# Linear attention: the reciprocal root of the output norm taken as a root on ScalarE and a reciprocal on VectorE

## The chip, the core and the metric

The kernel runs on one core of one Trainium2 chip. The metric is the device time of one execution in microseconds (us). A core has five engines that work through their own queues in order and wait for one another by semaphores: TensorE (PE, with its weight loads as PEld), VectorE (DVE), ScalarE (ACT), GpSimd (POOL) and SyncE (SP), whose queue issues most of the DMA transfers.

## The reference

The program is a backbone of two layers over 1024 latent tokens and 256 context tokens, each with 1024 features, in float32. Layer 0 mixes by a short gated convolution beside a bidirectional gated linear attention; layer 1 by a recurrence beside a spatial gate; each layer then applies an expert-choice mixture of 16 experts. The change is in the linear attention of layer 0, which has 4 heads of 128 value features and works on chunks of 64 tokens. Its readout normalises each head's output over its 128 features and multiplies it by a gate:

```python
def gla_readout(o, g, norm_g):
    bsz, heads, length, dv = o.shape
    o = o * lax.rsqrt(jnp.mean(o * o, axis=-1, keepdims=True) + NORM_EPS)
    o = o.transpose(0, 2, 1, 3).reshape(bsz, length, heads * dv)
    return (o * norm_g.astype(jnp.float32) * jax.nn.silu(g.astype(jnp.float32))).astype(g.dtype)
```

What the change touches is the factor `rsqrt(mean(o*o) + eps)`.

## The kernel before, in words

Features lie on the 128 partitions, tokens along the free dimension. The linear attention stage is written by hand for each engine: `pe_gla`, `act_gla` and `dve_gla`. All three run two passes, p = 0 and 1, each over a pair of heads. A pass has three parts. First the decayed keys are transposed on PE (L648) and copied by ACT (L1050). Then the states are summed over 20 chunks in both directions: PE forms the updates (L662), DVE adds (L1102, L1106), ACT scales the state that enters each chunk (L1058). Last come five groups, g = 0 to 4, of 256 tokens each; n = 5p + g counts them. The change is in this last part.

For one group the steps are these. PE forms the scores (L680), DVE masks them (`mask_scores`, four predicated copies, L1119), PE forms the outputs in PSUM banks 6 and 7 (`outputs`, L696 and L704). ACT squares them (`squares`, L1068). DVE multiplies the outputs by the norm's weight and the gate and writes them to `cat` (`gated`, L1132, two instructions). PE sums the squares over the partitions with a matrix of ones (`means`, L714, two passes of one matmul), which leaves the same sum on all partitions. ACT takes the reciprocal root of the mean: a logarithm of sum/128 + eps (L1077), then an exponential of -0.5 times that (L1078), both 128x512 and into the buffer `RS[n % 2]`. DVE multiplies `cat` by it (`scaled`, L1143).

The order of each engine within a pass is fixed by the code. PE: scores(0), then for each g: scores(g+1), means(g-1), outputs(g); at the end means(4) and a wait until all five groups are scaled (L724), before the next pass or the projection begins. ACT: for each g: the root of g-1, then the squares of g; at the end the root of 4. DVE: mask(0), then for each g: mask(g+1), scaled(g-1), gated(g); at the end scaled(4). The waits that tie them: outputs(g) waits until the scores of g are masked and gated(g-1) is done, since gated reads the banks that outputs writes; gated(g) waits for the squares of g; scaled(g) waits for the root of g.

`own.do(...)` issues an instruction and makes the same engine wait until it has ended. An ACT function needs its table; a load of a table shows as ACT_TABLE_LOAD ahead of the function's line. After the second pass DVE makes the gate matrices (`dve_gates`, L1170), ACT rounds the output weights (`act_weights_high`, L1193), and the projection of `pe_wout` follows (L766 to L768), for which `scaled` of all ten groups must be done. In SP's queue the loads of the residual tiles wait for the same (L1330).

Other roots in the kernel, of the row norms (L802), use Sqrt on ACT with a DVE reciprocal of one column behind it (L889); DVE has further small reciprocals at L1253, L1903 and L2046.

Of the kernel before, what the change touches and what calls it, by code (L numbers as in the profile page):

```python
# [9 lines left out]
ACT = mybir.ActivationFunctionType  # L10
AXX = mybir.AxisListType.X

P = 128
# [43 lines left out]
def build(nc, I, out):  # L57

    ctx = ExitStack()
    with ctx:  # L60
        def sem(name):
            return ctx.enter_context(nc.semaphore(name))

        def sb(name, words, dt=F32):
            return ctx.enter_context(nc.sbuf_tensor(name, [P, words], dt))
# [32 lines left out]
        epsc = sb("epsc", 1)  # L98
# [61 lines left out]
        RS = [R_W[:, 9216 + 512 * i:9216 + 512 * (i + 1)] for i in range(2)]  # L160
# [37 lines left out]
        ps = ctx.enter_context(nc.psum_tensor("ps", [P, 8, BANK], F32))  # L198
# [134 lines left out]
        outputs_done = sem("outputs_done")  # L333
        outputs_squared = sem("outputs_squared")
        square_means_done = sem("square_means_done")
        recip_roots_done = sem("recip_roots_done")
        outputs_scaled = sem("outputs_scaled")
        wout_loaded = sems("wout_loaded0 wout_loaded1")
        wout_high_done = sem("wout_high_done")
# [294 lines left out]
        def pe_gla(pe):  # L634
            pe.wait_ge(constants_made, N_CONST)
            for p in range(2):

                pe.wait_ge(keys_decayed, p + 1)
                for g in range(5):
                    n = 5 * p + g  # L640
# [67 lines left out]
                def means(g):  # L708

                    n = 5 * p + g  # L710
                    pe.wait_ge(outputs_squared, n + 1)
                    if g >= 2:
                        pe.wait_ge(recip_roots_done, n - 1)
                    pe.matmul(ps[:, n % 2, :], ones[:, :], SQ[n % 2], start=True, stop=True).then_inc(square_means_done, 1)  # L714

                scores(0)
# [300 lines left out]
        def act_exps(act, p):  # L1017

            if p == 0:
                act.wait_ge(decays_summed, 4)  # L1020
                act.wait_ge(conv_done, 4)
                act.wait_ge(spilled[0], 16 * 4)
                act.wait_ge(spilled[1], 16 * 4)
            else:
                act.wait_ge(keys_decayed, 1)
            for r in range(2):
                nc.scalar.activation(TMP[2 * r], BX[:, 2 * r + p, :], ACT.Exp, scale=1.0 / TAU)
                ins = nc.scalar.activation(TMP[2 * r + 1], BX[:, 2 * r + p, :], ACT.Exp, scale=-1.0 / TAU)
            ins.then_inc(decay_exps_done, 1)
# [14 lines left out]
        def act_gla(act, own):  # L1044
            act_exps(act, 1)
            for p in range(2):
                for g in range(5):
                    n = 5 * p + g
                    act.wait_ge(keys_transposed, n + 1)
                    nc.scalar.copy(ktok[:, 2 * g:2 * g + 2, :, :].rearrange("p t r d -> p (t r d)"),  # L1050
                                   ps[:, n % 2, :]).then_inc(key_tokens_copied, 1)
                for s in range(NCH - 1):
                    n = NCH * p + s
                    for r in range(2):
                        act.wait_ge(state_updated, 2 * n + r + 1)
                        c, c1 = order[r][s], order[r][s + 1]
                        i = (2 * r + p) * NCH + c
                        nc.scalar.activation(SIN[:, r, c1, :], TST[:, r, s % 2, :], ACT.Copy,  # L1058
                                             scale=dec[:, i:i + 1]).then_inc(state_in_scaled, 1)

                def squares(g):
                    n = 5 * p + g
                    act.wait_ge(outputs_done, n + 1)
                    if n == 0:
                        act.wait_ge(keys_decayed, 2)
                    if n >= 2:
                        act.wait_ge(square_means_done, n - 1)
                    nc.scalar.activation(SQ[n % 2].rearrange("p (h t) -> p h t", h=2), ps[:, 6:8, 0:256],  # L1068
                                         ACT.Square).then_inc(outputs_squared, 1)

                def reciprocal_roots(g):

                    n = 5 * p + g
                    act.wait_ge(square_means_done, n + 1)
                    if n >= 2:
                        act.wait_ge(outputs_scaled, n - 1)
                    own.do(nc.scalar.activation(RS[n % 2], ps[:, n % 2, :], ACT.Ln, bias=epsc[:, 0:1], scale=1.0 / P))  # L1077
                    nc.scalar.activation(RS[n % 2], RS[n % 2], ACT.Exp, scale=-0.5).then_inc(recip_roots_done, 1)  # L1078

                for g in range(5):  # L1080
                    if g >= 1:
                        reciprocal_roots(g - 1)
                    squares(g)
                reciprocal_roots(4)

        def dve_gla(dve, own):
            dve_decayed(dve, own, 1)
            dve.wait_ge(job_done, n_even_jobs)
            own.do(nc.vector.memset(R_H[:, 7680:9728], 0.0))
            for p in range(2):  # L1090
                for s in range(NCH):
                    n = NCH * p + s
                    if s % 4 == 0:
                        dve.wait_ge(updates_done, (n // 4) + 1)
                    for r in range(2):
                        u = ps[:, 2 * (s // 4 % 2) + order[r][s] % 2, (s % 4) * P:(s % 4 + 1) * P]
                        if s >= 2:
                            dve.wait_ge(state_in_scaled, 38 * p + 2 * (s - 2) + r + 1)
                        elif p == 1 and s == 0 and r == 0:
                            dve.wait_ge(state_in_scaled, 38)  # L1100
                        if s == 0:
                            ins = nc.vector.tensor_copy(TST[:, r, 0, :], u)  # L1102
                        else:
                            i = (2 * r + p) * NCH + order[r][s - 1]
                            dve.wait_ge(state_updated, 2 * (n - 1) + r + 1)
                            ins = nc.vector.scalar_tensor_tensor(out=TST[:, r, s % 2, :], in0=TST[:, r, (s - 1) % 2, :],  # L1106
                                                                 scalar=dec[:, i:i + 1], in1=u,
                                                                 op0=ALU.mult, op1=ALU.add)
                        ins.then_inc(state_updated, 1)

                def mask_scores(g):
                    n = 5 * p + g
                    dve.wait_ge(scores_done, n + 1)
                    if n >= 2:
                        dve.wait_ge(outputs_done, n - 1)
                    for r in range(2):
                        mask = (maskf, maskb)[r].bitcast(U32).unsqueeze(1).broadcast_to([P, 2, P])
                        for hh in range(2):
                            ins = nc.vector.copy_predicated(  # L1119
                                attS[:, n % 2, r, 256 * hh:256 * (hh + 1)].rearrange("p (q i) -> p q i", q=2), mask,  # L1120
                                ps[:, 4 + hh, 256 * r:256 * (r + 1)].rearrange("p (q i) -> p q i", q=2))
                    ins.then_inc(scores_masked, 1)

                def gated(g):

                    n = 5 * p + g
                    dve.wait_ge(outputs_squared, n + 1)
                    dve.wait_ge(features_reloaded, 32)
                    for hh in range(2):
                        h = 2 * p + hh  # L1130
                        o = cat[:, 4 + h, g * 256:(g + 1) * 256]
                        ins = nc.vector.scalar_tensor_tensor(out=o, in0=ps[:, 6 + hh, 0:256],  # L1132
                                                             scalar=vcol[:, VEC["ev_norm_g"] + h:VEC["ev_norm_g"] + h + 1],
                                                             in1=o, op0=ALU.mult, op1=ALU.mult)
                    ins.then_inc(outputs_gated, 1)

                def scaled(g):

                    n = 5 * p + g
                    dve.wait_ge(outputs_gated, n + 1)  # L1140
                    dve.wait_ge(recip_roots_done, n + 1)
                    o = cat[:, 4 + 2 * p:6 + 2 * p, g * 256:(g + 1) * 256]
                    nc.vector.tensor_tensor(o, o, RS[n % 2].rearrange("p (h t) -> p h t", h=2), ALU.mult).then_inc(outputs_scaled, 1)  # L1143

                mask_scores(0)
                for g in range(5):
                    if g < 4:
                        mask_scores(g + 1)
                    if g >= 1:
                        scaled(g - 1)  # L1150
                    gated(g)
                scaled(4)


# [1204 lines left out]
```

## Time and profile before

| | us |
|---|---|
| median of 3 runs | 2751.07 (2750.8 to 2752.52) |
| the profiled execution, its own time | 2752.06 |
| span of the profiled execution | 2750.2 |
| PE busy in the span | 2413.2 (88%) |
| DVE busy | 1798.6 (65%) |
| ACT busy | 1419.8 (52%) |
| the five groups of the first pass, first squares to last scaling | 510.1 to 537.8 |
| the same of the second pass | 567.2 to 594.9 |

The span runs from the first to the last instruction that the profile records. A row of a timeline gives the start of an instruction or of a run of like instructions, how long it took, the engine, the line of the kernel, and in brackets how long the engine sat idle before it and what ended the wait. A name such as R_W or R_C is the region of memory that the tile lies in; `RS` and the squares lie in R_W, `cat` in R_C. Lines are those of the kernel before.

### The profile page before, as it was taken

The page shows a single profiled execution, that of the slowest core. Times are in us where ns is not written, and L with a number is a line of the kernel's source. Part 1 is how long each engine was busy: PE and PEld are TensorE (multiplying, and loading weights), DVE is VectorE, ACT ScalarE, POOL GpSimd, SP SyncE. Part 2 cuts the span into 40 slices and gives each one's busy share as a digit, 9 for nine tenths or more (in the row PEclk, how much of TensorE's full clock was granted, in tenths as well). Part 3 has the DMA queues.
Part 4 walks back from the last instruction along what each step waited for, and adds up shares of the span by engine and source line. Part 5 has one row for each costly group of instructions (what it writes and reads, how often), then busy time and mean ns, then how long its engine had stood idle before and what let it go on. Part 6 is the DMA issues. An engine that isn't in the chain of part 4 may idle for free.

```text
span 2750.2 us, 33784 instructions
## 1 busy us (share of the span) xinstructions
PE 2413.2 (88%) x13000; PEld 1838.5 (67%) x13000; DVE 1798.6 (65%) x1998; ACT 1419.8 (52%) x1409; POOL 186.3 (7%) x220
## 2 busy tenths in 40 slices
PE   4899999779958999999999947879793799999994
PEld 2687777658816666666666636766583688888883
DVE  5522222554467888888888755455647699999995
ACT  6400102653415666666666552566242577777774
POOL 0000000000000110101111000000000111111100
PEclk9899999789959999999999978989896899999997
DMA  6014443205475788878878740110251799999995
GB/s 231 23 53 139 150 142 138 101 17 180 146 265 188 288 287 302 289 286 294 301 282 292 277 129 27 35 27 23 98 209 69 269 379 392 390 389 390 390 384 190
DMA packets 186850, 582.08 MB, mean 212 GB/s; under 512 B 13192, under 2 KB 57984, under 8 KB 180352
## 3 DMA queue, kind: packets, MB, share of 16 engines
q1 hardware_dynamic: 171488, 526.43, 51.1%
q0 software_dynamic: 12192, 48.24, 6.4%
q10 hardware_dynamic: 3072, 6.03, 0.6%
q8 instruction: 70, 1.15, 0.2%
q14 instruction: 28, 0.23, 0.0%
HBM read 533.48 MB, written 47.19 MB: 211 GB/s over the span
## 4 chain that ended last, share of the span: by engine, by line
PE 82%; DVE 8%; ACT 5%; DMA 3%; issue 2%; SPq 0%; POOL 0%; ACTq 0%; POOLq 0%; DVEq 0%
PE ps L1469 13%; PE ps L1470 13%; PE ps L1471 13%; PE ps L1482 6%; PE ps L567 5%; PE ps L568 5%; PE ps L569 5%; PE ps L766 2%; PE ps L768 2%; PE ps L767 2%; PE ps L486 1%; PE ps L781 1%; PE ps L541 1%; PE ps L1490 1%; PE ps L586 1%
## 5 line engine op out<-in xcount | busy, mean ns | idle before, releaser
L1682 DVE TENSOR_TENSOR R_H_r<-R_M,R_W_r 128x2048 fp32r<-128x2048 f32 x336 | 762.0, 2289 | 143.8 <-ACT R_W_r L1585 143.6
L1585 ACT CAST R_W_r<-R_M 128x2048 fp32r<-128x2048 f32 x336 | 640.3, 1913 | 222.2 <-PE ps L1471 82.2
L1471 PE MATMUL ps<-R_W_r,R_C_r 128*128 128x512 f32 x1536 | 607.6, 396 | 0.0
L1469 PE MATMUL ps<-R_W_r,bc_r 128*128 128x512 f32 x1024 | 413.5, 404 | 13.2 <-DVE R_C_r L1700 9.7
L1470 PE MATMUL ps<-R_H_r,bc_r 128*128 128x512 f32 x1024 | 405.8, 396 | 0.0
L1471 PEld LDWEIGHTS ps<-R_W_r,R_C_r 128*128 128x128 f32 x1536 | 291.5, 190 | 65.4
L567 PE MATMUL ps<-R_H_r,R_W_r 128*128 128x512 f32 x728 | 270.8, 372 | 36.6 <-DVE R_W_r L882 25.1
L568 PE MATMUL ps<-R_C_r,R_W_r 128*128 128x512 f32 x728 | 264.9, 364 | 0.0
L569 PE MATMUL ps<-R_H_r,R_W_r 128*128 128x512 f32 x728 | 264.1, 363 | 0.0
L1469 PEld LDWEIGHTS ps<-R_W_r,bc_r 128*128 128x128 f32 x1024 | 194.2, 190 | 70.8 <-issue 17.2
L1470 PEld LDWEIGHTS ps<-R_H_r,bc_r 128*128 128x128 f32 x1024 | 194.5, 190 | 41.5
L1469 PE MATMUL ps<-R_W_r,R_M_r 128*128 128x512 f32 x512 | 202.6, 396 | 7.0 <-DVE R_C L1772 4.5
L1470 PE MATMUL ps<-R_H_r,R_M_r 128*128 128x512 f32 x512 | 202.4, 395 | 0.0
L567 PEld LDWEIGHTS ps<-R_H_r,R_W_r 128*128 128x128 f32 x728 | 139.0, 191 | 84.6 <-issue 50.0
L882 DVE TENSOR_TENSOR R_W_r<-R_W,R_W_r 128x1024 fp32r<-128x1024 f32 x41 | 49.4, 1222 | 170.6 <-ACT R_W_r L878 170.0
L878 ACT CAST R_W_r<-R_W 128x1024 fp32r<-128x1024 f32 x41 | 42.3, 1049 | 222.6 <-DMA R_W<-in_ev_w_in 200.5
L1482 PE MATMUL ps<-R_M,R_C 128*32 128x512 f32 x1344 | 154.2, 596 | 0.0
L569 PEld LDWEIGHTS ps<-R_H_r,R_W_r 128*128 128x128 f32 x728 | 138.8, 191 | 21.7
L568 PEld LDWEIGHTS ps<-R_C_r,R_W_r 128*128 128x128 f32 x728 | 139.1, 191 | 19.5
L766 PE MATMUL ps<-R_H_r,R_M_r 128*128 128x512 f32 x288 | 115.3, 400 | 15.8 <-DVE R_C_r L1212 15.8
L1469 PEld LDWEIGHTS ps<-R_W_r,R_M_r 128*128 128x128 f32 x512 | 97.8, 191 | 40.6 <-issue 19.8
L1682 DVE TENSOR_TENSOR R_H_r<-R_H,R_W_r 128x2048 fp32r<-128x2048 f32 x48 | 109.9, 2289 | 14.0 <-ACT R_W_r L1585 14.0
(277 smaller groups left out, 3580.0 us busy)
## 6 DMA issues: line engine op xcount, KB each, us to landing
R_M<-in_moe_w_gate SPq DMA_DIRECT2D x114, 1024.0 KB, 7.0
R_M<-in_moe_w_down SPq DMA_DIRECT2D x112, 1024.0 KB, 7.0
R_M<-in_moe_w_up SPq DMA_DIRECT2D x110, 1024.0 KB, 7.2
bc<-in_ada_w SPq DMA_DIRECT2D x24, 1024.0 KB, 5.0
R_H<-in_moe_w_up SPq DMA_DIRECT2D x18, 1024.0 KB, 9.9
R_W<-in_ada_w SPq DMA_DIRECT2D x16, 1024.0 KB, 7.5
R_H<-in_moe_w_down SPq DMA_DIRECT2D x16, 1024.0 KB, 10.2
R_H<-in_moe_w_gate SPq DMA_DIRECT2D x14, 1024.0 KB, 9.6
```

Of the source, the lines that this page charges most:

```text
L567: pe.matmul(o, wh[:, k, :], tokens_of(R_Hr, k, c0, cn), start=(k == 0), stop=False)
L568: pe.matmul(o, wh[:, k, :], tokens_of(R_Cr, k, c0, cn), start=False, stop=False)
L569: ins = pe.matmul(o, wl[:, k, :], tokens_of(R_Hr, k, c0, cn), start=False, stop=(k == KC - 1))
L766: pe.matmul(o, xh, whi_out[:, k, cs], start=(k == 0), stop=False)
L767: pe.matmul(o, xh, wlo_out[:, k, cs], start=False, stop=False)
L768: ins = pe.matmul(o, xl, whi_out[:, k, cs], start=False, stop=(k == KC - 1))
L1469: pe.matmul(o, hi[:, k, :], wh[:, kk, cs], start=(k == 0), stop=False)
L1470: pe.matmul(o, hi[:, k, :], wl[:, kk, cs], start=False, stop=False)
L1471: ins = pe.matmul(o, lo[:, k, 0:P], wh[:, kk, cs], start=False, stop=(k == KC - 1))
L1482: ins = pe.matmul(ps[32 * q:32 * q + C, cbank, :], full[:, 2 * j + kk, P:P + C], w[:, kk, c * BANK:(c + 1) * BANK], start=(j == 0), stop=( ...
L1585: nc.scalar.copy(whi[j], raw[slot + j]).then_inc(unit_high_done, 1)
L1682: nc.vector.tensor_tensor(wlo[j], raw[slot + j], whi[j], ALU.subtract).then_inc(unit_low_done, 1)
```

## The change

The logarithm and the exponential on ACT go; ACT takes a Sqrt of sum/128 + eps into `RS`. DVE takes the reciprocal of `RS` in place, 128x512, at the head of `scaled`, waits for it, and multiplies as before. The semaphore is renamed. Nothing else moves.

```diff
                     if g >= 2:
-                        pe.wait_ge(recip_roots_done, n - 1)
+                        pe.wait_ge(roots_done, n - 1)
...
-                def reciprocal_roots(g):
+                def roots(g):
 
                     n = 5 * p + g
                     act.wait_ge(square_means_done, n + 1)
                     if n >= 2:
                         act.wait_ge(outputs_scaled, n - 1)
-                    own.do(nc.scalar.activation(RS[n % 2], ps[:, n % 2, :], ACT.Ln, bias=epsc[:, 0:1], scale=1.0 / P))
-                    nc.scalar.activation(RS[n % 2], RS[n % 2], ACT.Exp, scale=-0.5).then_inc(recip_roots_done, 1)
+                    nc.scalar.activation(RS[n % 2], ps[:, n % 2, :], ACT.Sqrt, bias=epsc[:, 0:1],
+                                         scale=1.0 / P).then_inc(roots_done, 1)
...
                     dve.wait_ge(outputs_gated, n + 1)
-                    dve.wait_ge(recip_roots_done, n + 1)
+                    dve.wait_ge(roots_done, n + 1)
                     o = cat[:, 4 + 2 * p:6 + 2 * p, g * 256:(g + 1) * 256]
+                    own.do(nc.vector.reciprocal(RS[n % 2], RS[n % 2]))
                     nc.vector.tensor_tensor(o, o, RS[n % 2].rearrange("p (h t) -> p h t", h=2), ALU.mult).then_inc(outputs_scaled, 1)
```

## Rows read from the trace of the kernel before

**Rows 1.** The page: busy time of PE to POOL, and the chain by engine.

```profile
PE 2413.2 (88%) x13000; PEld 1838.5 (67%) x13000; DVE 1798.6 (65%) x1998; ACT 1419.8 (52%) x1409; POOL 186.3 (7%) x220
...
PE 82%; DVE 8%; ACT 5%; DMA 3%; issue 2%; SPq 0%; POOL 0%; ACTq 0%; POOLq 0%; DVEq 0%
```

**Rows 2.** Timeline of one group of pass 0: start, us, engine, line, idle before.

```profile
516.45 0.88 DVE L1132 SCALAR_TENSOR_TENSOR R_C<-ps,vcol,R_C 128x256 f32<-128x256 f32 x2 [0.93 <-ACT R_W L1068]
...
516.65 1.13 PE L714 MATMUL ps<-R_W,ones 128*128 128x512 f32 x2
517.25 1.44 DVE L1119 COPY_PREDICATED R_H<-bc,ps 128x256 f32<-128x256 uint32 x4
...
517.62 1.95 PE L696 MATMUL ps<-R_H,R_M 128*128 128x128 f32 x16
517.82 0.69 ACT L1077 ACTIVATE R_W<-ps,epsc 128x512 f32<-128x512 f32 x1
518.52 1.28 ACT L1078 ACT_TABLE_LOAD   x1
...
519.49 2.00 PE L704 MATMUL ps<-R_M,R_H 64*128 64x64 f32 x32
...
520.55 0.69 DVE L1143 TENSOR_TENSOR R_C<-R_C,R_W 128x512 f32<-128x512 f32 x1 [1.87 <-ACT R_W L1078]
...
521.54 0.60 ACT L1068 ACTIVATE R_W<-ps 128x512 f32<-128x512 f32 x1 [1.09 <-PE ps L704]
...
522.17 0.88 DVE L1132 SCALAR_TENSOR_TENSOR R_C<-ps,vcol,R_C 128x256 f32<-128x256 f32 x2 [0.93 <-ACT R_W L1068]
```

**Rows 3.** Timeline of the end of pass 0, from the gating of group 3.

```profile
527.89 0.88 DVE L1132 SCALAR_TENSOR_TENSOR R_C<-ps,vcol,R_C 128x256 f32<-128x256 f32 x2 [0.93 <-ACT R_W L1068]
...
533.10 0.88 DVE L1132 SCALAR_TENSOR_TENSOR R_C<-ps,vcol,R_C 128x256 f32<-128x256 f32 x2 [0.50 <-ACT R_W L1068]
...
533.12 1.12 PE L714 MATMUL ps<-R_W,ones 128*128 128x512 f32 x2 [0.70 <-ACT R_W L1068]
534.38 0.69 ACT L1077 ACTIVATE R_W<-ps,epsc 128x512 f32<-128x512 f32 x1
535.08 1.28 ACT L1078 ACT_TABLE_LOAD   x1
536.38 0.63 ACT L1078 ACTIVATE R_W<-R_W 128x512 f32<-128x512 f32 x1
537.11 0.69 DVE L1143 TENSOR_TENSOR R_C<-R_C,R_W 128x512 f32<-128x512 f32 x1 [3.13 <-ACT R_W L1078]
...
537.86 4.16 PE L648 MATMUL ps<-ident,R_M 128*128 128x128 f32 x20 [3.61 <-DVE R_C L1143]
```

**Rows 4.** Waits from 495 to 595 us: who for whom, total, times, longest.

```profile
DVE R_C L1143 <- ACT R_W L1078: 23.8, 10, 3.1
```

**Rows 5.** Single lines of ScalarE: table loads, ns min/median/max, first and last start.

```profile
L1077 ACT ACT_TABLE_LOAD  x10: 1283/1283/1283, 510.7 to 590.2; - x10
...
L802 ACT ACT_TABLE_LOAD  x16: 1283/1283/1283, 18.2 to 2078.5; - x16
```

**Rows 6.** Single lines of VectorE: small reciprocals, and a one-column TENSOR_SCALAR, same columns.

```profile
L889 DVE RECIPROCAL st<-st x38: 161/164/166, 19.8 to 2080.1; 128x1 f32<-128x1 f32 x38
...
L1903 DVE RECIPROCAL st<-st x8: 154/155/164, 2731.7 to 2741.5; 128x1 f32<-128x1 f32 x8
...
L2046 DVE RECIPROCAL vsd<-vsd x3: 166/176/176, 1806.9 to 1836.4; 128x3 f32<-128x3 f32 x2, 128x2 f32<-128x2 f32 x1
...
L1247 DVE TENSOR_SCALAR st<-st x18: 153/154/159, 652.8 to 2091.1; 128x1 f32<-128x1 f32 x18
```

**Rows 7.** Windows of 1 us: busy PE, PEld, DVE, ACT, POOL; PEclk, DMA, GB/s.

```profile
537.00:538.00 1.00, 0.14 (x1) 0.15 (x2) 0.69 (x1) 0.01 (x1) 0.00 (x0) 1.00 0.00 0
...
539.00:540.00 1.00, 1.00 (x6) 0.78 (x5) 0.00 (x0) 0.73 (x2) 0.00 (x0) 0.50 0.00 0
```

**Rows 8.** Timeline: the first outputs of pass 0.

```profile
504.79 3.34 PE L696 MATMUL ps<-R_H,R_M 128*128 128x128 f32 x16
```

More of the change, by code:

```diff
@@ L335, in build @@
         square_means_done = sem("square_means_done")
-        recip_roots_done = sem("recip_roots_done")
+        roots_done = sem("roots_done")
         outputs_scaled = sem("outputs_scaled")
@@ L1076, in reciprocal_roots @@
                         act.wait_ge(outputs_scaled, n - 1)
-                    own.do(nc.scalar.activation(RS[n % 2], ps[:, n % 2, :], ACT.Ln, bias=epsc[:, 0:1], scale=1.0 / P))
-                    nc.scalar.activation(RS[n % 2], RS[n % 2], ACT.Exp, scale=-0.5).then_inc(recip_roots_done, 1)
+                    nc.scalar.activation(RS[n % 2], ps[:, n % 2, :], ACT.Sqrt, bias=epsc[:, 0:1],
+                                         scale=1.0 / P).then_inc(roots_done, 1)
                 for g in range(5):
                     if g >= 1:
-                        reciprocal_roots(g - 1)
+                        roots(g - 1)
                     squares(g)
-                reciprocal_roots(4)
+                roots(4)
         def dve_gla(dve, own):
```

## The prediction

> **What bounds the kernel now.** The page comes first: TensorE is busy for 88% of the span and holds 82% of the chain that ended last, VectorE 8%, ScalarE 5% [rows 1]. These are averages over many stages; the change lies in the two runs of five groups of the linear attention, some 55 of 2750 us, so the next view is the timeline of one group.
>
> There, from one gating (L1132) to the next, 5.72 us pass (516.45 to 522.17) [rows 2]. Follow the order of release: gating ends at 517.33, only then may the outputs of the next group overwrite the banks, and L696 and L704 fill TensorE until 521.49; the squares follow at 521.54 with 0.60, and the next gating at 522.17. That ring, gating, outputs, squares, gating, sets the pace. The reciprocal root is not in it. ScalarE runs logarithm, table load and exponential behind the squares and is then idle for 1.09 until TensorE's outputs end. VectorE waits twice: 1.87 for the exponential before the scaling (L1143), and then, with the scaling done, another 0.93 for the squares. So the wait of 1.87 is no loss: what ends last is the wait behind it, on the squares. Its free time per group is 1.87 + 0.93 = 2.80.
>
> The root is in the path in one place only, the end of a pass, because nothing is left to run beside it: TensorE waits until group 4 is scaled, idle for 3.61 [rows 3]. The second pass is the same: if each pass waits three times 1.87 and twice 3.13 (the second value stands at the end, where no masks come between), that is 11.87, two passes 23.7; the waits show 23.8 in ten times [rows 4].
>
> **ScalarE's part.** Per group a table load of 1.28, an exponential of 0.63 and a second load go; a Sqrt takes the logarithm's place with the same operands, so I take 0.69 for it [rows 2]. Twenty loads become one if Sqrt shares its table with the Square and Copy between: L802, a Sqrt for each of 38 row norms (38 reciprocals behind them) and also with Squares and Copies around it, needed 16 loads, not 38 [rows 5, 6]. In eight of ten groups all of it is worth nothing, since it lies under TensorE's outputs. In the last group of each pass, 535.08 to 537.01 leaves the path: 1.28 + 0.63 and the gaps [rows 3]. A load that stays ahead of each Sqrt would change nothing either, since it lies under the sum of squares (L714), as the logarithm's does now.
>
> How much is a load worth where it counts? In the row it ends at 536.36 and the exponential begins at 536.38 [rows 3]: 1.28 and no more. The Trainium skill, "ScalarE: Activation LUTs", section "What ACT_TABLE_LOAD costs", adds a drain of about 1.38 us to that, 2.66 in all for each switch of sets. By it the end of a pass would give back 1.4 more, and the estimate below would fall by 2.8 us over both passes; the trace shows no such gap, so the sum leaves it out.
>
> **VectorE's part.** A reciprocal of 128x512 is added to each scaling, X us long, in the stage's ten groups, with a wait for its end (I allow 0.05). Behind it in VectorE's queue stand the multiplication and the next gating, and for that gating waits TensorE. No row shows a reciprocal of this width; the small ones must give it [rows 6]. Three columns take 176 ns, two 166, one 164 (median). From one to three that is 6 ns a column, from two to three 10; and one column of TENSOR_SCALAR takes 154, 10 less than the reciprocal. The extremes, 166 or 154 for one column against 176 for three, give 5 and 11. An ordinary operation of this width, the multiplication, takes 0.69 for 512 columns [rows 2], 1.3 ns a column or less. So the rows speak for a slow reciprocal. I take 8, midway between 6 and 10: X = 0.155 + 512 x 0.008 = 4.25 us, with ends at 5 and 11 ns, 2.7 and 5.8 us. The lower bound by the nearest operation of this width is 0.69; it is kept as a rival.
>
> The Trainium skill, "VectorE: DVE Perf Modes", section "First, the fixed hardware budget", says that the reciprocal is an iterative divide with a repeat count of 8 at 0.96 GHz; by that 512 columns are an estimated 4.27 us and with the 0.155 of a small one X is 4.42, the sum +15.3.
>
> **The sum.** With 2.80 free, a reciprocal of 4.25 no longer fits. VectorE's own round from gating to gating: the masks end 2.24 after the gating began (516.45 to 518.69) [rows 2], then 0.02, X, 0.05, the multiplication 0.69, 0.03, so 3.03 + X = 7.28 against 5.72: +1.56. The root is ready in time (Sqrt at 517.82 to 518.51, masks until 518.69). This holds for the steps to groups 1, 2 and 3: three times X - 2.69, which is 4.7.
>
> For the end of a pass count from the gating of group 3 (527.89) [rows 3]. No masks follow; group 3's reciprocal and scaling put the next gating at 0.80 + X + 0.80 = 5.85, against 5.21 now. The outputs and squares of group 4, its sum and its Sqrt hang on gating 3 and come as now: Sqrt over at 7.18 (535.07). VectorE is free at 6.73, so the root is last. Reciprocal from 7.20, wait and multiplication: over at 7.94 + X = 12.19, against 9.91 now (537.80): X - 1.97 = +2.28. In this the saved 1.9 of exponential and load is contained.
>
> One pass: 4.7 + 2.3 = 7.0; both: +13.9 us. In general, above X = 2.69, it is twice (4X - 10.04). Behind each pass all is waiting: the transposes of the second (L648), and for the projection TensorE, ScalarE and the queue of loads; the chain there runs on from the scaling, so I let all of it through. The profiled execution took 2752.06 with a span of 2750.2, and lies 0.99 above the median; the shift goes onto the median: 2751.07 + 13.9 = 2765.0.
>
> **TensorE's clock.** After the idle end of pass 0 the granted clock is still 1.00 of 2.4 GHz at 537 us, then 0.50, the level of 1.2 GHz, at 539, while the transposes run [rows 7]. The idle time there grows from 3.6 to about 5.9. The transposes run at the lower level now too, so I cost this at nothing; a level that comes back a few us sooner or later can move the sum by 2 either way.
>
> **The rivals.**
> First, **a reciprocal at the common pace**, and then no slowdown: one mechanism, L1143's new neighbour, price X = 0.69. Then it fits into the 2.80 and only the ends of the passes count, 2 x (0.69 - 1.97) = -2.6 us: 2748.5. For it: two columns cost only 2 ns more than one, and no reciprocal in the trace is 25 ns above an ordinary one-column operation [rows 6]. Against it: the step from two to three. It decides below X = 1.97; between there and 2.69 the loss is under 1.5. Chance 0.11.
> Second, **the clock falls inside the groups**. TensorE, 5.7 busy of 5.72 now, would idle for about 1.5 in each 7.28. At the lower level L696 took 3.34 instead of 1.95 [rows 2, 8]; with all its work doubled, about 11.4 a group, TensorE and not VectorE would set the pace, 4.1 above 7.28. In half of the eight inner steps that adds 16: 2781. Against it: that the clock stayed full through three idle us after pass 0 [rows 7]. Chance 0.07.
> Third, **ScalarE's relief counts in full**: 19 loads of 1.283 and ten exponentials of 0.63 are 30.7 us, 2720.4. ScalarE's wait of 1.09 for the outputs in every group speaks against it [rows 2]. Chance 0.02. The Trainium skill's rule on the same page, "Table sets: the hidden batching unit", to batch calls by set, would promise even 50 us at its 2.66 a load; the trace has the loads hidden.
>
> **The numbers.** The forecast, VectorE as the new bound with X between 2.7 and 5.8, has 0.80. Its ends are 2 x (4 x 2.72 - 10.04) = +1.7 and 2 x (4 x 5.79 - 10.04) = +26: 2752.5 to 2777.5, and that is the range, with the rivals' 0.20 outside. 0.2%, about what a measurement of this kernel tells from no change, is 5.5 us, which X = 3.2 gives (6 ns a column). I put 0.73 of the forecast's 0.80 above it: with the clock's 0.07 slower has 0.80. Within 0.2% fall the common pace and the forecast's low end, 0.11 + 0.07 = 0.18; faster has 0.02.
>
> **What would show it.** Right: reciprocals of about 4.3 on VectorE; gatings 7.3 apart; VectorE's wait for the squares gone, and in its place waits of ScalarE and TensorE for VectorE; one table load in the groups instead of twenty; 12.2 from the gating of group 3 to the last scaling. Wrong: a reciprocal under 2 us with a VectorE that still waits for squares; gatings over 9 apart with a granted clock of 0.50; or a later stage that takes the delay up, seen if the projection starts 14 later and the span does not end later.

## The result, and the profile after

Before 2751.79 us, after 2755.51 us (medians of 20 runs each); the ratio is 1.0017, interval 1.0010 to 1.0024, so the change costs about 4.7 us, between 2.8 and 6.6 (the two medians differ by 3.7). The forecast was slower by 13.9: the sign was right, the size nearly three times too large. The page after the change (span 2755.5 us, profiled execution 2757.25 us) gives these busy times and this chain by engine, to be set against [rows 1]:

```profile
PE 2412.6 (88%) x13000; PEld 1837.3 (67%) x13000; DVE 1829.9 (66%) x2008; ACT 1387.8 (50%) x1379; POOL 185.8 (7%) x220
...
PE 81%; DVE 10%; ACT 5%; DMA 3%; issue 2%; SPq 0%; POOL 0%; ACTq 0%; POOLq 0%; DVEq 0%
```

VectorE has 31.3 us more work, ScalarE 32.0 less, and the share of VectorE in the chain rose from 8% to 10%. The thirty instructions that ScalarE no longer has are ten exponentials, nineteen table loads at L1077 and L1078, and one load at L802 (15 where there were 16), where the table of Sqrt is now already loaded. The new instruction and the one table load left, as single lines (ns min/median/max, first and last start):

```profile
L1143 DVE RECIPROCAL R_W<-R_W x10: 3342/3352/3354, 512.0 to 593.9; 128x512 f32<-128x512 f32 x10
...
L1077 ACT ACT_TABLE_LOAD  x1: 1283/1283/1283, 509.8 to 509.8; - x1
```

The reciprocal takes 3.35 us where 4.25 was forecast. Next come lines of the timeline (start, us, engine, line, idle before). Those from 516.00 to 522.10 are one group of pass 0, the counterpart of [rows 2]:

```profile
509.23 0.60 ACT L1068 ACTIVATE R_W<-ps 128x512 f32<-128x512 f32 x1 [10.79 <-PE ps L704]
...
516.00 0.87 DVE L1132 SCALAR_TENSOR_TENSOR R_C<-ps,vcol,R_C 128x256 f32<-128x256 f32 x2
516.79 1.43 DVE L1119 COPY_PREDICATED R_H<-bc,ps 128x256 f32<-128x256 uint32 x4
516.94 0.69 ACT L1077 ACTIVATE R_W<-ps,epsc 128x512 f32<-128x512 f32 x1 [1.40 <-PE ps L714]
...
518.11 3.34 DVE L1143 RECIPROCAL R_W<-R_W 128x512 f32<-128x512 f32 x1
...
521.02 0.60 ACT L1068 ACTIVATE R_W<-ps 128x512 f32<-128x512 f32 x1 [3.40 <-PE ps L704]
521.49 0.69 DVE L1144 TENSOR_TENSOR R_C<-R_C,R_W 128x512 f32<-128x512 f32 x1
...
522.10 0.87 DVE L1132 SCALAR_TENSOR_TENSOR R_C<-ps,vcol,R_C 128x256 f32<-128x256 f32 x2
...
528.19 0.87 DVE L1132 SCALAR_TENSOR_TENSOR R_C<-ps,vcol,R_C 128x256 f32<-128x256 f32 x2
...
533.71 0.87 DVE L1132 SCALAR_TENSOR_TENSOR R_C<-ps,vcol,R_C 128x256 f32<-128x256 f32 x2
534.58 0.69 ACT L1077 ACTIVATE R_W<-ps,epsc 128x512 f32<-128x512 f32 x1 [1.22 <-PE ps L714]
535.36 3.35 DVE L1143 RECIPROCAL R_W<-R_W 128x512 f32<-128x512 f32 x1 [0.78 <-ACT R_W L1077]
538.75 0.69 DVE L1144 TENSOR_TENSOR R_C<-R_C,R_W 128x512 f32<-128x512 f32 x1
...
539.50 4.65 PE L648 MATMUL ps<-ident,R_M 128*128 128x128 f32 x20 [4.96 <-DVE R_C L1144]
...
567.81 0.60 ACT L1068 ACTIVATE R_W<-ps 128x512 f32<-128x512 f32 x1 [10.28 <-PE ps L704]
...
597.33 0.69 DVE L1144 TENSOR_TENSOR R_C<-R_C,R_W 128x512 f32<-128x512 f32 x1
```

From gating to gating it is now 6.10 (516.00 to 522.10) instead of 5.72, and no VectorE line of that group has an idle time in brackets. The gating, which waited 0.93 for the squares, waits no more: the squares are over at 521.62, and VectorE gets to the gating only at 522.10. ScalarE, relieved, waits 3.40 for TensorE's outputs, against 1.09. VectorE sets the pace. The lines from 528.19 to 539.50 are the end of the pass, against [rows 3]: from the gating of group 3 to the end of the last scaling 11.25 (528.19 to 539.44) against 9.91, and TensorE idles for 4.96 instead of 3.61.

Each pass, first squares to last scaling, takes 30.21 (509.23 to 539.44 and 567.81 to 598.02) against 27.7: 2.5 each, 5.0 in both. That agrees with the measured difference, which lies between 2.8 and 6.6. Outside the passes the two profiles differ too, in both directions: from the end of pass 0 to the first squares of pass 1 it took 28.37 against 29.38 before. That stretch varies between 28.2 and 29.4 over all the profiles of this case, so what lies outside the passes is not resolved here.

### The profile page after: what moved, and what is told of

Its sections match the earlier page's. It is cut to its first block, busy times and chain, and to the rows that moved or that the text cites. A ratio compares the mean times of both kernels' runs of the same rounds, so it can differ in the third digit from the quotient of the medians.

```text
span 2755.5 us, 33764 instructions
## 1 busy us (share of the span) xinstructions
PE 2412.6 (88%) x13000; PEld 1837.3 (67%) x13000; DVE 1829.9 (66%) x2008; ACT 1387.8 (50%) x1379; POOL 185.8 (7%) x220
## 4 chain that ended last, share of the span: by engine, by line
PE 81%; DVE 10%; ACT 5%; DMA 3%; issue 2%; SPq 0%; POOL 0%; ACTq 0%; POOLq 0%; DVEq 0%
PE ps L1470 13%; PE ps L1472 13%; PE ps L1471 13%; PE ps L1483 6%; PE ps L567 5%; PE ps L568 5%; PE ps L569 5%; PE ps L766 2%; PE ps L768 2%; PE ps L767 2%; PE ps L486 1%; PE ps L781 1%; PE ps L541 1%; PE ps L1491 1%; PE ps L586 1%
## 5 line engine op out<-in xcount | busy, mean ns | idle before, releaser
L1470 PE MATMUL ps<-R_W_r,bc_r 128*128 128x512 f32 x1024 | 413.4, 404 | 13.0 <-DVE R_C_r L1701 9.5
L1470 PEld LDWEIGHTS ps<-R_W_r,bc_r 128*128 128x128 f32 x1024 | 194.1, 190 | 70.6 <-issue 16.4
L1470 PE MATMUL ps<-R_W_r,R_M_r 128*128 128x512 f32 x512 | 203.3, 397 | 7.0 <-DVE R_C L1773 4.5
L766 PE MATMUL ps<-R_H_r,R_M_r 128*128 128x512 f32 x288 | 115.5, 401 | 15.9 <-DVE R_C_r L1213 15.9
L1470 PEld LDWEIGHTS ps<-R_W_r,R_M_r 128*128 128x128 f32 x512 | 98.1, 192 | 40.7 <-issue 19.8
```

What stands on the lines that cost most here:

```text
L766: pe.matmul(o, xh, whi_out[:, k, cs], start=(k == 0), stop=False)
L1470: pe.matmul(o, hi[:, k, :], wh[:, kk, cs], start=(k == 0), stop=False)
```

## The experiments

One theory stood against two rivals. A step is the time from one gating to the next. The theory (A) is VectorE's occupancy: a step takes 2.74 + X where that exceeds TensorE's ring of 5.72 (the 6.09 to 6.10 measured less 3.35), and the end of a pass, from the gating of group 3 to the last scaling, takes 7.94 + X; X is the length of the reciprocal. The rivals are the place of the reciprocal ahead of the gating (B), and costs outside the two passes, above all the clock (C). "First squares to last scaling" of pass 0 is called the pass below; before 27.70, after 30.21.

**ScalarE's half alone.**

```diff
-                    own.do(nc.vector.reciprocal(RS[n % 2], RS[n % 2]))
```

> ScalarE's half of the change alone: Sqrt in place of logarithm and exponential, the reciprocal left out, so cat is multiplied by the root (what the reciprocal computes is missing). Theory A (VectorE's occupancy: one step from gating to gating takes 2.74 + X us of VectorE, X the reciprocal's length, wherever that is above TensorE's ring of 5.72; the end of a pass, from the gating of group 3 to the last scaling, takes 7.94 + X): steps back at 5.72, the end 7.9 instead of 9.91 before and 11.25 after, 2.0 less per pass than before, in all 4 us faster than before (about 2748). Theory C (the stage itself is not what costs; the loss comes from the clock and from what follows): steps may shorten, but the whole stays 3 us or more slower than before.

2747.47 us; ratio to before 0.9987 (0.9978 to 0.9997). The pass took 25.65. Its first line and the end of pass 0 in the timeline:

```profile
509.87 0.60 ACT L1068 ACTIVATE R_W<-ps 128x512 f32<-128x512 f32 x1 [11.03 <-PE ps L704]
...
521.93 0.88 DVE L1132 SCALAR_TENSOR_TENSOR R_C<-ps,vcol,R_C 128x256 f32<-128x256 f32 x2 [2.87 <-ACT R_W L1068]
...
527.65 0.88 DVE L1132 SCALAR_TENSOR_TENSOR R_C<-ps,vcol,R_C 128x256 f32<-128x256 f32 x2 [2.87 <-ACT R_W L1068]
...
534.04 0.69 ACT L1077 ACTIVATE R_W<-ps,epsc 128x512 f32<-128x512 f32 x1 [1.22 <-PE ps L714]
534.83 0.69 DVE L1143 TENSOR_TENSOR R_C<-R_C,R_W 128x512 f32<-128x512 f32 x1 [1.09 <-ACT R_W L1077]
```

Steps are 5.72 (521.93 to 527.65), and from the gating of group 3 to the last scaling it is 7.87 (527.65 to 535.52). So nineteen table loads and ten exponentials, 30.7 us of ScalarE, are worth 2.0 us per pass, all of it at the end, as the forecast had it. Theory C falls: without the reciprocal the loss is gone, and the two passes together (4.1 shorter than before) agree with the 4.5 by which the medians differ.

**Half the reciprocal.**

```diff
-                    own.do(nc.vector.reciprocal(RS[n % 2], RS[n % 2]))
+                    own.do(nc.vector.reciprocal(RS[n % 2][:, 0:256], RS[n % 2][:, 0:256]))
```

> The reciprocal on 256 of the 512 columns only (the other half of the tokens is multiplied by the root). Theory A: at 3.35 us for 512 columns and 0.155 for one, 6.25 ns a column, X is 1.75; 2.74 + 1.75 = 4.5 fits under 5.72, so the steps are back at 5.72 and VectorE waits for the squares again; the end of a pass 9.7 against 9.91 before; in all 0.4 us faster than before, not to be told from it. Rival B (not the length but the place of the reciprocal, ahead of the gating, costs): steps stay near 6.1 or fall only in part, and the loss of the changed kernel stays at half or more.

2750.95 us; ratio 0.9997 (0.9987 to 1.0007). The reciprocal as a single line, and then two gatings of the timeline:

```profile
L1143 DVE RECIPROCAL R_W<-R_W x10: 1752/1753/1754, 513.5 to 591.6; 128x256 f32<-128x256 f32 x10
```

```profile
522.76 0.88 DVE L1132 SCALAR_TENSOR_TENSOR R_C<-ps,vcol,R_C 128x256 f32<-128x256 f32 x2 [1.08 <-ACT R_W L1068]
...
528.48 0.88 DVE L1132 SCALAR_TENSOR_TENSOR R_C<-ps,vcol,R_C 128x256 f32<-128x256 f32 x2 [1.09 <-ACT R_W L1068]
```

256 columns take 1.753, 512 take 3.352: 6.25 ns for each further column. With 1.75 the step is 5.72 again and VectorE waits 1.08 for the squares; the pass took 27.44, 0.26 less than before. The reciprocal stands where it stood, ahead of the gating, and the steps are back: it is its length that costs and not its place (B). With 2.75 + X against 5.72 a reciprocal of up to about 2.97 would fit, an estimate from these two lengths.

**The reciprocal twice.**

```diff
                     own.do(nc.vector.reciprocal(RS[n % 2], RS[n % 2]))
+                    own.do(nc.vector.reciprocal(RS[n % 2], RS[n % 2]))
```

> The reciprocal issued twice in each group (its second undoes the first, so cat is multiplied by the root). Theory A: X is 6.7 to 6.75, steps 9.5 against 6.1 in the changed kernel, the end of a pass 14.7; 3.4 more in each of four intervals of each pass, 27 us slower than the changed kernel, 32 than before, about 2784. The rival of the clock: TensorE idles 3.7 us of each step of 9.5; if the granted clock falls to 0.50 inside the groups, steps are 11 us or more and the kernel over 2795.

2791.81 us in one run. The gatings of pass 0 in the timeline, its last scaling, and two gatings of pass 1:

```profile
510.62 0.87 DVE L1132 SCALAR_TENSOR_TENSOR R_C<-ps,vcol,R_C 128x256 f32<-128x256 f32 x2 [4.39 <-ACT R_W L1068]
...
520.15 0.87 DVE L1132 SCALAR_TENSOR_TENSOR R_C<-ps,vcol,R_C 128x256 f32<-128x256 f32 x2
...
529.64 0.87 DVE L1132 SCALAR_TENSOR_TENSOR R_C<-ps,vcol,R_C 128x256 f32<-128x256 f32 x2
...
539.12 0.87 DVE L1132 SCALAR_TENSOR_TENSOR R_C<-ps,vcol,R_C 128x256 f32<-128x256 f32 x2
...
555.74 0.69 DVE L1145 TENSOR_TENSOR R_C<-R_C,R_W 128x512 f32<-128x512 f32 x1
...
605.38 0.87 DVE L1132 SCALAR_TENSOR_TENSOR R_C<-ps,vcol,R_C 128x256 f32<-128x256 f32 x2
...
616.30 0.87 DVE L1132 SCALAR_TENSOR_TENSOR R_C<-ps,vcol,R_C 128x256 f32<-128x256 f32 x2
```

The steps are 9.53, 9.49 and 9.48, as expected. The end was expected wrongly at 14.7: it took 17.31 (539.12 to 556.43). That figure let the last reciprocal start with the root at 7.2, but with two of them VectorE comes free only after the gating of group 4, at 9.2; from there two reciprocals and the scaling make 16.6, and the rest is a wait of 0.69 for a late root. The whole is 36 us above the changed kernel instead of 27, and the clock has a part in it. Windows of pass 0 (busy PE, PEld, DVE, ACT, POOL; granted clock; DMA share, GB/s):

```profile
510.00:520.00 10.00, 7.66 (x84) 5.98 (x82) 9.31 (x9) 3.84 (x5) 0.00 (x0) 1.00 0.00 0
520.00:530.00 10.00, 7.53 (x66) 6.49 (x66) 9.93 (x11) 1.28 (x2) 0.00 (x0) 0.83 0.01 2
...
540.00:547.00 7.00, 6.17 (x41) 5.35 (x42) 6.91 (x3) 0.60 (x1) 0.00 (x0) 0.61 0.00 0
```

TensorE idles between its groups (3.50 before the outputs of group 2), and the granted clock is in part at the 1.2 GHz level. While VectorE's round of 9.5 covers it this costs nothing; in pass 1 one step of 10.92 (605.38 to 616.30) shows where it no longer did.

**VectorE's half alone.**

```diff
-                    nc.scalar.activation(RS[n % 2], ps[:, n % 2, :], ACT.Sqrt, bias=epsc[:, 0:1],
-                                         scale=1.0 / P).then_inc(roots_done, 1)
+                    own.do(nc.scalar.activation(RS[n % 2], ps[:, n % 2, :], ACT.Ln, bias=epsc[:, 0:1], scale=1.0 / P))
+                    nc.scalar.activation(RS[n % 2], RS[n % 2], ACT.Exp, scale=0.5).then_inc(roots_done, 1)
```

> VectorE's half of the change alone: logarithm and exponential of +0.5 on ScalarE as before, both table loads, and the reciprocal on VectorE. The root is then ready 3.9 us after the squares instead of 2.0. Theory A with this later root: steps alternate between about 7.9 and 6.1, the end of a pass 13.2; 5 us per pass more than the changed kernel, so 10 us slower than it and 15 slower than before, about 2766, and the VectorE waits for the exponential again in some steps. If ScalarE's relief is worth nothing inside the groups even with the reciprocal there: steps 6.1 as in the changed kernel, and only the ends of the passes cost, 2 x 1.9: about 2759.

2780.22 us in one run, 28 above before: more than either figure. Lines of pass 0 in its timeline, from the first squares to the last scaling:

```profile
511.38 0.60 ACT L1068 ACTIVATE R_W<-ps 128x512 f32<-128x512 f32 x1 [11.07 <-PE ps L704]
...
523.50 3.68 PE L704 MATMUL ps<-R_M,R_H 64*128 64x64 f32 x32
...
527.86 0.88 DVE L1132 SCALAR_TENSOR_TENSOR R_C<-ps,vcol,R_C 128x256 f32<-128x256 f32 x2 [1.58 <-ACT R_W L1068]
...
533.76 3.35 DVE L1143 RECIPROCAL R_W<-R_W 128x512 f32<-128x512 f32 x1 [3.29 <-ACT R_W L1078]
...
537.76 0.87 DVE L1132 SCALAR_TENSOR_TENSOR R_C<-ps,vcol,R_C 128x256 f32<-128x256 f32 x2
...
550.36 0.69 DVE L1144 TENSOR_TENSOR R_C<-R_C,R_W 128x512 f32<-128x512 f32 x1
```

and one window of the same stretch:

```profile
524.00:528.00 4.00, 4.00 (x40) 4.00 (x41) 2.38 (x3) 0.76 (x2) 0.00 (x0) 0.50 0.01 4
```

VectorE waits up to 3.29 for the exponential, so the relief of ScalarE does count once a long reciprocal stands behind the root. Beyond that, TensorE idled (2.06 before the outputs at 521.11), the clock fell to 0.50, L704 took 3.68 instead of 2.00, and the gating waited 1.58 for the squares again; the step from 527.86 to 537.76 is 9.90. The pass took 39.67 where the expected steps and end make some 36 with the 0.6 ahead of the first gating. Pass 1 took 41.19, so the two passes hold 25.5 of the 28. The rival that the forecast gave 0.07 is real, in this kernel. In the changed kernel it did not happen inside the groups: windows of both its passes hold the full level, with TensorE busy for 4.99 to 5.88 of 6.00 us.

```profile
516.00:522.00 6.00, 5.88 (x67) 4.84 (x67) 5.97 (x9) 1.28 (x2) 0.00 (x0) 1.00 0.01 3
522.00:528.00 6.00, 5.16 (x51) 4.11 (x52) 5.96 (x9) 1.28 (x2) 0.00 (x0) 1.00 0.00 0
...
582.00:588.00 6.00, 4.99 (x52) 3.93 (x51) 5.61 (x7) 1.37 (x3) 0.00 (x0) 1.00 0.00 0
```

There it falls in pass 0 only in the idle end: 0.78 from 536 to 538 us and 0.50 from 538 to 540. Before the change it fell at the same place (1.00 at 537 us, 0.50 at 539 [rows 7]).

**The gating ahead of the reciprocal.**

```diff
-                    if g >= 1:
-                        scaled(g - 1)
-                    gated(g)
+                    gated(g)
+                    if g >= 1:
+                        scaled(g - 1)
```

> VectorE's order changed: the gating of a group ahead of the reciprocal and scaling of the group before. Theory A (occupancy): VectorE has the same work in each round, so the inner steps stay at 6.1 except the first (5.7), and at the end two reciprocals stand behind the last gating: 14.1 from the gating of group 3 to the last scaling instead of 11.25; 2.4 per pass slower than the changed kernel, about 5 in all. Rival B (the place ahead of the gating costs): all steps back at 5.72.

2760.04 us in one run. The gatings from group 1 on, and the last scaling:

```profile
516.14 0.88 DVE L1132 SCALAR_TENSOR_TENSOR R_C<-ps,vcol,R_C 128x256 f32<-128x256 f32 x2 [3.49 <-ACT R_W L1068]
...
522.25 0.87 DVE L1132 SCALAR_TENSOR_TENSOR R_C<-ps,vcol,R_C 128x256 f32<-128x256 f32 x2
...
529.01 0.88 DVE L1132 SCALAR_TENSOR_TENSOR R_C<-ps,vcol,R_C 128x256 f32<-128x256 f32 x2 [0.57 <-ACT R_W L1068]
...
542.38 0.69 DVE L1144 TENSOR_TENSOR R_C<-R_C,R_W 128x512 f32<-128x512 f32 x1
```

The inner steps did not return to 5.72: 6.11, then 6.76, where 6.1 was expected. In the longer one the masks, now behind a reciprocal, delay TensorE, whose scores waited 1.22 for them (L680 at 522.40). The end took 14.06 (529.01 to 543.07), as expected, and the pass 33.27, 3.1 more than after. So B gets no support here either. As the new order also moved the masks, the half reciprocal is the cleaner evidence against B; what this run shows by itself is that the order chosen in the change is the better of the two.

**One instruction for the factor.**

```diff
-                    nc.scalar.activation(RS[n % 2], ps[:, n % 2, :], ACT.Sqrt, bias=epsc[:, 0:1],
+                    nc.scalar.activation(RS[n % 2], ps[:, n % 2, :], ACT.Abs_reciprocal_sqrt, bias=epsc[:, 0:1],
                                          scale=1.0 / P).then_inc(roots_done, 1)
...
-                    own.do(nc.vector.reciprocal(RS[n % 2], RS[n % 2]))
```

> One ScalarE instruction for the whole factor: the activation function of the reciprocal root (Abs_reciprocal_sqrt) in place of Sqrt, and no reciprocal on VectorE. If it evaluates like Sqrt, steps 5.72 and the end of a pass 7.9 as without the reciprocal: 4 us faster than before, 8 faster than the changed kernel, about 2748. If its table does not hold Square, a load stands ahead of each root, under the sum of squares, and the time is the same.

2748.54 us; ratio to before 0.9988 (0.9979 to 0.9997), and 7.0 below the changed kernel on the same chip. It beats both, the kernel before by little. The root as single lines, then the end of pass 0 in the timeline:

```profile
L1077 ACT ACTIVATE R_W<-ps,epsc x10: 687/687/692, 511.3 to 587.3; 128x512 f32<-128x512 f32 x10
L1077 ACT ACT_TABLE_LOAD  x1: 1283/1283/1283, 509.9 to 509.9; - x1
```

```profile
527.07 0.87 DVE L1132 SCALAR_TENSOR_TENSOR R_C<-ps,vcol,R_C 128x256 f32<-128x256 f32 x2 [2.87 <-ACT R_W L1068]
...
534.25 0.69 DVE L1143 TENSOR_TENSOR R_C<-R_C,R_W 128x512 f32<-128x512 f32 x1 [1.10 <-ACT R_W L1077]
```

One load for both passes, 0.69 for the function, and 7.87 from the gating of group 3 to the last scaling (527.07 to 534.94), as without the reciprocal; the pass took 25.66. Against the kernel without the reciprocal one table load comes back at the row norms, L802 (16 instead of 15), so there the Sqrt no longer finds its table loaded.

**The change again.** The same kernel.

> The changed kernel once more, for a second profile beside the first. Its 20 runs lie in two groups, 2752.6 to 2756.3 and 2757.2 to 2760.6. Theory A: the two passes take the same 30.2 us each (first squares to last scaling) whichever group the run is in; what differs is the time after the passes, with the granted clock at 0.50 for longer in the slower group. If instead the reciprocal or the steps differ between profiles, the stage itself has two speeds.

2755.58 us; ratio to before 1.0014 (1.0005 to 1.0023); eleven runs, 2753.2 to 2757.4. The profiled execution took 2753.23, against 2757.25 of the first profile, and the pass 30.22 against 30.21: the stage has one speed. The projection begins (L766) at 617.4 against 617.2, the expert products (L1470) at 830.5 against 833.0, the final norm (L1896) at 2733.1 against 2737.4. So the 4.1 us between the two spans lie behind the passes. A part may go with the clock: from 600 to 700 us the mean granted clock is 0.92 in the first profile and 0.95 here. It is not shown: before the change it is 0.97 there, and yet the way from the projection to the expert products took 216.1 us, no less than the 215.8 of the first profile and more than the 213.1 here. What sets how soon the clock comes back was not found, and the two groups that the expectation speaks of are not explained; these eleven runs show no gap between two groups.

## Why the prediction was right and wrong

Right: the reading that the root is hidden in eight of ten groups and lies in the path at the two ends; that the relief of ScalarE is worth some 2 us per pass (1.97 forecast, 2.0 measured alone); that the twenty loads become one; that VectorE becomes the bound with no wait for the squares left; and the sign. That the second pass and the projection inherit all of it, as the forecast had it, is in line with the times but not shown by the profiles, where the stretches outside the passes differ by about 1 us in either direction. The 2.66 us a switch of the Trainium skill ("ScalarE: Activation LUTs", "What ACT_TABLE_LOAD costs") do not show here: with one switch and the exponential gone from it, the end of a pass gave back 2.0, the 1.28 and 0.63 of the rows and no more. The rule of the forecast's third rival, to batch calls by set, stands on this page of the Trainium skill too ("ScalarE: Activation LUTs", "Table sets: the hidden batching unit"); here nineteen loads and ten exponentials were worth 4 us.

Wrong was the size, in two terms of the sum.

First, X. The step "I take 8, midway between 6 and 10" failed: the slope is 6.25 ns a column, next to the 6 that the medians from one to three columns gave [rows 6]. The 10 came from single instructions that differ by a few ns, and averaging it with 6 gave noise half the weight. The forecast had the price of 6 ns itself: X = 3.2, and 5.5 us in all. That 6 came so close is partly luck, since it rests on 12 ns over two columns. The Trainium skill's repeat count of 8 ("VectorE: DVE Perf Modes", "First, the fixed hardware budget"), read as eight cycles a column at the 0.96 GHz of that page's "Specifications", would make 512 columns an estimated 4.27, or 4.42 with the 0.155 of a small one. Measured are 3.35, so read in this way it does not give the duration. X enters the sum eight times (three steps and an end, two passes): 8 x 0.90 = 7.2 us too much.

Second, VectorE's round was counted as 3.03 + X with gaps of 0.02 to 0.05 between its instructions; measured is 6.10 with X = 3.35, so 2.75 + X. The starts show why: masks from 516.79 for 1.43 end at 518.22, the reciprocal starts at 518.11; the gating starts at 522.10, the scaling ahead of it ends at 522.18. In these records, of two such instructions in a row the second begins before the first has ended. [Rows 2] had this already, in a mask at 517.25 behind a gating that ends at 517.33, and it was used there and not at the other joints. Six steps of 0.28 are 1.7 us. The end of a pass came as in the sum, 7.94 + 3.35 = 11.29 against 11.25.

13.9 - 7.2 - 1.7 = 5.0, the 5.0 that the two passes show. The mechanism was right, and no other term is needed for the passes.

The leverage deserves a word: only what exceeds VectorE's free time in a step costs, some 3 us. A forecast of X a quarter too long (4.25 for 3.35) made the loss of a step four times too large (1.56 forecast, 0.38 measured, with the second term).

The halves do not add: ScalarE's alone gains 4, VectorE's alone loses 28 (one run, with the clock's part in it), both together lose about 5. An earlier root is worth nothing inside the groups while VectorE has time to wait for it, and much when a long reciprocal follows.

## What to carry to other kernels

Moving work to an engine with free time in a stage costs only what exceeds that time, so the estimate hangs on the one duration that is not in the trace: measure it, or take the slope of a median over the widest span of sizes, not the mean of two small differences, and price the change at both ends of what that leaves open. A step that relieves a hidden engine is worth what it has on the path, here the two ends of the passes; ask of each half by itself, and of both together. Before a function is split over two engines, look for one instruction that gives it.

## What the runs showed of the hardware

A float32 reciprocal on VectorE costs 6.25 ns a column (1.753 us for 256, 3.352 for 512), about five times the multiplication of the same width with its two operands (0.69). The activation function of the reciprocal root runs at the pace of Sqrt (687 ns for 128x512 from PSUM) and needed no load between Squares and Copies, one load for its ten uses.

TensorE's granted clock can fall inside a stage that another engine paces. It fell to 0.50 in the two kernels where TensorE had idled for 3.50 and for 2.06 us before the outputs (L696). It did not fall inside the groups of the changed one, where TensorE's idle times in the groups of pass 0 were at most 0.70. In the kernel with the exponential and the reciprocal the loss was 28 us where 15 were expected, and 25.5 of it lie in the two passes; that the clock makes up the difference is read from the rows at 0.50 and not shown by a run of its own.
